# Both row chunks go through an own block's weights together, and the first block comes in four common tiles

**Profiler page.** How to read it: one execution, slowest core, us unless ns; L and a number is a source line. 1 busy time by engine, 2 the same in 40 slices (tenths; PEclk the granted TensorE clock), 3 DMA queues, 4 the chain that set the end, 5 groups by cost and what they waited for, 6 DMA issues and landing times.

```text
span 292.5 us, 4822 instructions; the slowest of 8 cores (291.4 to 292.5 us)
## 1 busy us (share of the span) xinstructions
PE 281.2 (96%) x1411; PEld 235.9 (81%) x1411; DVE 196.3 (67%) x393; ACT 142.8 (49%) x291; POOL 13.3 (5%) x25
## 2 busy tenths in 40 slices
PE   6899998999999999999999999999999999999992
PEld 6798766888888888887888888888888898789881
DVE  2677559788988778768378368547746944728553
ACT  4667499978455445535356057136415524333030
POOL 0000100000000100001001001000100000001100
PEclk9999999999999999999999999999999999999998
DMA  5999983973995643343223323211204004534303
GB/s 140 322 324 334 342 279 106 295 255 118 277 315 187 149 135 111 92 112 126 75 65 110 109 72 110 108 37 39 71 1 146 0 9 195 167 136 154 63 14 129
DMA packets 15256, 42.62 MB, mean 146 GB/s; under 512 B 1920, under 2 KB 2048, under 8 KB 15232
## 3 DMA queue, kind: packets, MB, share of 16 engines
q1 hardware_dynamic: 15088, 42.32, 45.6%
q10 hardware_dynamic: 144, 0.00, 0.0%
HBM read 41.27 MB, written 1.05 MB: 145 GB/s over the span
## 4 chain that ended last, share of the span: by engine, by line
PE 82%; DMA 5%; DVE 3%; ACT 3%; issue 3%; SPq 2%; POOL 1%; DVEq 0%; POOLq 0%; ACTq 0%
PE proj L808 40%; PE proj L683 22%; PE proj L911 7%; DMA kv_sb<-w_blocks 5%; PE ps_state L747 4%; PE proj L854 3%; DVE w_sb L1296 2%; SPq L527 2%; ACT w_sb L1027 1%; PE ps_pair L824 1%; PE ps_pair L828 1%; PE ps_pair L891 1%; PE ps_pair L888 1%; PE ps_turn L731 1%; PE ps_turn L841 1%
## 5 line engine op out<-in xcount | busy, mean ns | idle before, releaser
L808 PE MATMUL proj<-w_sb,x_sb 128*128 128x512 f32 x504 | 120.0, 394 | 0.3 <-ACT tok L1125 0.3
L808 PEld LDWEIGHTS proj<-w_sb,x_sb 128*128 128x128 f32 x504 | 93.1, 188 | 19.5 <-issue 0.5
L683 PE MATMUL proj<-w_sb,x_sb 128*128 128x512 f32 x336 | 79.4, 393 | 1.5 <-DVE w_sb L1296 1.3
L683 PEld LDWEIGHTS proj<-w_sb,x_sb 128*128 128x128 f32 x336 | 62.2, 188 | 15.5 <-issue 2.9
L1101 ACT CAST x_sb<-stage 128x512 fp32r<-128x512 f32 x30 | 18.1, 623 | 39.3 <-DVE stage L1403 37.3
L1432 DVE TENSOR_TENSOR x_sb<-stage,x_sb 128x512 fp32r<-128x512 f32 x30 | 20.2, 686 | 17.9 <-ACT x_sb L1101 17.8
L662 POOL TENSOR_TENSOR rs<-zs,minus_half 128x1 f32<-128x1 f32 x16 | 9.9, 626 | 194.6 <-DVE zs L1367 194.6
L1018 ACT ACTIVATE stage<-stage 128x1024 f32<-128x1024 f32 x14 | 14.9, 1066 | 2.7 <-DMA stage<-x_rows 2.7
L1403 DVE TENSOR_TENSOR stage<-stage,proj 128x512 f32<-128x512 f32 x12 | 8.2, 683 | 11.2 <-PE proj L772 11.2
L1432 DVE TENSOR_TENSOR x_sb<-s_sb,x_sb 128x512 fp32r<-128x512 f32 x12 | 8.3, 692 | 9.0 <-ACT x_sb L1101 8.4
L747 PEld LDWEIGHTS ps_state<-kv_sb 128*128 128x128 f32 x112 | 13.7, 191 | 0.6
(11 more groups left out here) (181 smaller groups left out, 360.5 us busy)
## 6 DMA issues: line engine op xcount, KB each, us to landing
stage<-x_rows SPq DMA_DIRECT2D x17, 512.0 KB, 4.4
stage<-x_turned SPq DMA_DIRECT2D x24, 256.0 KB, 2.8
stage<-w_blocks SPq DMA_DIRECT2D x8, 512.0 KB, 6.3
kv_sb<-w_blocks SPq DMA_DIRECT2D x7, 512.0 KB, 8.5
stage<-w_out_att SPq DMA_DIRECT2D x4, 512.0 KB, 4.5
stage<-w_out_ret SPq DMA_DIRECT2D x4, 512.0 KB, 3.7
biased<-w_pairs SPq DMA_DIRECT2D x3, 512.0 KB, 6.6
stage<-x_turned SPq DMA_DIRECT2D x2, 512.0 KB, 7.2
```

Source lines behind the costliest of these rows:

```text
L683: mm = nc.tensor.matmul(bank[:, 0:width], rows(xp, k), w_part(b, wp, k), start=(first and k == ks[0] and xp + wp == 0), stop=(last and k = ...
L808: mm = nc.tensor.matmul(bank[:, :], left(g, xp)[:, k, :], w_sb[:, RIGHT_SLOT[p], wp, k, :], start=(p in ("P1", "P5", "P2") and k == 0 and ...
```

**Old kernel.**

- times of three runs: 294.49, 295.31, 334.47 us
- profiled execution, time: 294.28 us
- profiled execution, span of its slowest core: 292.5 us (cores 291.4 to 292.5)
- TensorE products busy: 281.2 us, 96%
- VectorE busy: 196.3 us, 67%
- ScalarE busy: 142.8 us, 49%
- chain that ended last: TensorE 82%, DMA 5%, VectorE 3%, ScalarE 3%
- DMA: 42.62 MB, mean 146 GB/s

**Reference program.**

```python
h = rms_norm(x, g_pre)                                  # x: (1, 2048, 1024)
proj = jnp.einsum('bsd,dc->bsc', h, w_in)               # w_in: (1024, 3328)
rq, rk, rv, rg, aq, ak, av, ag = jnp.split(proj, bounds, axis=-1)
ret = retention(rq, rk, rv) * jax.nn.silu(rg)           # 4 heads of 128, chunks of 128, float32
att = swa_sink_attention(aq, ak, av, sinks) * jax.nn.silu(ag)   # 8 heads of 64, 2 kv heads, window 128
out = jnp.einsum('bsc,cd->bsd', jnp.concatenate([ret, att], -1), w_out)
x = x + rms_norm(out, g_post)
```

**Change tried.** The weights of akav and the own rows now share four tiles of 512 KB, ("f", 0) to ("f", 3); tile i holds the weight tiles 2i and 2i+1 and the same k tiles of both own chunks. `AKAV_TURNS` takes the chunk before ("x", 2) in three parts instead of one. From block 2 (ag) to block 5 (rv), `own_block` takes each weight tile for both chunks in turn, with the transposes between pieces. ScalarE's and VectorE's lists are put in another order around it. Block 6 (rk) is as before.

```diff
@@ -51,14 +51,14 @@
 
 COL = {"rq": 0, "rk": 512, "rv": 1024, "rg": 1536, "aq": 2048, "ak": 2560, "av": 2688, "ag": 2816}
 BLOCKS = ["aq", "akav", "ag", "rg", "rq", "rv", "rk"]
-W_PIECES = [2 if b == "akav" else 4 for b in BLOCKS]
+W_PIECES = 4
 
 W_HOME = [(0, 1), (2,), (3, 4), (0, 1), (3, 4), (0, 1), (3, 4)]
 RV, RK = BLOCKS.index("rv"), BLOCKS.index("rk")
 
 
 AKAV = BLOCKS.index("akav")
-UNITS = [(AKAV, OWN), (AKAV, 0), (AKAV, 1)]
+UNITS = [(AKAV, t) for t in range(OWN + 1)]
 UNITS += [(b, t) for b in range(len(BLOCKS)) if b != AKAV for t in range(OWN)]
 OWN_UNITS = len(UNITS)
 BANKED = [u for u in UNITS if u[0] != AKAV]
@@ -118,23 +118,36 @@
 
 FIRST_STEPS = []
 EARLY_LOADS = []
-for _piece, _ks, _per in ((("w", 1, 0), (0, 1), 1), (("o",), (0, 1), 2), (("w", 1, 0), (2, 3), 1), (("o",), (2, 3), 2),
-                          (("x", 2), (0, 1, 2, 3, 4, 5, 6, 7), 4), (("w", 1, 1), (4, 5, 6, 7), 1),
-                          (("o",), (4, 5, 6, 7), 2), (("w", 0, 0), (0, 1), 1), (("w", 0, 1), (2, 3), 1),
-                          (("w", 0, 2), (4, 5), 1), (("w", 0, 3), (6, 7), 1)):
-    FIRST_STEPS += [(_piece, _ks[_i:_i + _per]) for _i in range(0, len(_ks), _per)]
-    EARLY_LOADS.append((_piece, _ks))
-EARLY_LOADS += [("ident", None), (("w", 2, 0), None), (("w", 2, 1), None)]
-
-
-AKAV_TURNS = [(0, (0, 1)), (1, (0, 1)), (0, (2, 3)), (1, (2, 3)), (2, range(KT)), (0, (4, 5)), (1, (4, 5)),
-              (0, (6, 7)), (1, (6, 7))]
+
+
+def first_steps(piece, *steps):
+    EARLY_LOADS.append(piece)
+    FIRST_STEPS.extend((piece, ks) for ks in steps)
+
+
+def first_tile_steps(i):
+    return (2 * i,), (2 * i + 1,), (2 * i, 2 * i + 1)
+
+
+first_steps(("f", 0), *first_tile_steps(0))
+first_steps(("f", 1), *first_tile_steps(1))
+first_steps(("x", 2), (0, 1, 2, 3))
+first_steps(("f", 2), *first_tile_steps(2))
+FIRST_STEPS.append((("x", 2), (4, 5, 6, 7)))
+first_steps(("f", 3), *first_tile_steps(3))
+for _p in range(4):
+    first_steps(("w", 0, _p), (2 * _p,), (2 * _p + 1,))
+EARLY_LOADS += ["ident", ("w", 2, 0), ("w", 2, 1)]
+
+
+AKAV_TURNS = [(0, (0, 1)), (1, (0, 1)), (0, (2, 3)), (1, (2, 3)), (2, (0, 1, 2, 3)), (0, (4, 5)), (1, (4, 5)),
+              (2, (4, 5)), (0, (6, 7)), (1, (6, 7)), (2, (6, 7))]
 
 WARM_UPS = 10
 
 
 PIECES = [("n", 0), ("w", 2, 2), ("w", 2, 3), ("n", 1), ("n", 2)]
-PIECES += [("w", b, p) for b in range(3, len(BLOCKS)) for p in range(W_PIECES[b])]
+PIECES += [("w", b, p) for b in range(3, len(BLOCKS)) for p in range(W_PIECES)]
 PIECES += [("x", 3), ("n", 3), ("h", 2), ("n", 4), ("n", 5)]
 
 
...
@@ -210,12 +223,11 @@
         def by_head(ap):
             return ap.rearrange("p (h n) -> p h n", n=P)
 
-        early_home = {("o",): flat(stage[:, 0:2, :]), ("x", 2): stage[:, 2, :],
+        early_home = {("f", 0): flat(v_own[:, :, :]), ("f", 1): stage[:, 0, :], ("f", 2): flat(biased[:, :, :]),
+                      ("f", 3): stage[:, 1, :], ("x", 2): stage[:, 2, :],
                       ("w", 0, 0): flat(tok[:, :, :]), ("w", 0, 1): flat(q_t[:, :, :]),
-                      ("w", 0, 2): flat(k_t[:, :, :]), ("w", 0, 3): flat(kv_sb[:, 0, :, :]), ("w", 1, 0): flat(v_own[:, :, :]),
-                      ("w", 1, 1): flat(biased[:, :, :]),
-                      ("w", 2, 0): flat(gates[:, 0, :, :]),
-                      ("w", 2, 1): flat(gates[:, 1, :, :])}
+                      ("w", 0, 2): flat(k_t[:, :, :]), ("w", 0, 3): flat(kv_sb[:, 0, :, :]),
+                      ("w", 2, 0): flat(gates[:, 0, :, :]), ("w", 2, 1): flat(gates[:, 1, :, :])}
 
         k_sb, v_sb = kv_sb[:, 0, :, :], kv_sb[:, 1, :, :]
         ak_f, av = akav[:, 0, :, :], akav[:, 1, :, :]
...
@@ -509,22 +510,15 @@
                 return x_turned[ROW_ORDER[chunk], :, :, :].rearrange("h p c -> p h c")
 
             def load_early(i):
-                piece, part = EARLY_LOADS[i]
+                piece = EARLY_LOADS[i]
                 if piece == "ident":
                     sp.dma_start(ident, consts[:, C_IDENT:C_IDENT + P]).then_inc(ident_in, 16)
-                    return
-                if piece[0] == "x":
+                elif piece[0] == "x":
                     sp.dma_start(early_home[piece].rearrange("p (h c) -> p h c", h=2),
                                  turned_rows(piece[1])).then_inc(early_in[i], 16)
-                    return
-                if piece[0] == "o":
-                    raw = x_own[part[0] // 2, :, :] if part[0] < HALF_KT else x_own_late
-                elif piece[1] == AKAV:
-                    raw = w_akav[part[0] // 2, :, :] if part[0] < HALF_KT else w_akav_late
-                else:
-                    raw = source(piece)
-                cols = slice(0, DM) if part is None else tile_cols(piece, part)
-                sp.dma_start(early_home[piece][:, cols], raw).then_inc(early_in[i], 16)
+                else:
+                    raw = first[piece[1], :, :] if piece[0] == "f" else source(piece)
+                    sp.dma_start(early_home[piece], raw).then_inc(early_in[i], 16)
 
             def load(n):
                 before = [m for m in range(n) if HOME[m] == HOME[n]]
@@ -533,9 +527,9 @@
                 elif HOME[n] == 3:
                     sp.wait_ge(warmed, 1)
                 else:
-                    kept = {0: (("o",), (2, 3)), 1: (("o",), (6, 7)), 2: (("x", 2), (4, 5, 6, 7)),
+                    kept = {0: (("f", 1), (2, 3)), 1: (("f", 3), (6, 7)), 2: (("x", 2), (4, 5, 6, 7)),
                             4: (("w", 0, 3), (7,)), 5: (("w", 0, 1), (3,)), 6: (("w", 0, 2), (5,)),
-                            7: (("w", 1, 0), (3,)), 8: (("w", 1, 1), (7,))}[HOME[n]]
+                            7: (("f", 0), (0, 1)), 8: (("f", 2), (4, 5))}[HOME[n]]
                     sp.wait_ge(first_lo, FIRST_STEPS.index(kept) + 1)
                 home = piece_home(n)
                 if PIECES[n][0] == "x":
@@ -689,16 +683,31 @@
                 n = BANKED.index((b, t))
                 if n >= 4:
                     pe.wait_ge(*evacuated(n - 4))
-                for p in range(W_PIECES[b]):
+                for p in range(W_PIECES):
                     if t == 0:
                         pe.wait_ge(split_lo, nth_split(("w", b, p)))
-                    mm = project(own_bank(b, t), b, partial(x_part, t), w_tiles(b, p), SEC, p == 0,
-                                 p == W_PIECES[b] - 1)
+                    mm = project(own_bank(b, t), b, partial(x_part, t), w_tiles(p), SEC, p == 0,
+                                 p == W_PIECES - 1)
                 mm.then_inc(unit_done, 1)
 
+
+
+            def own_block(b, after):
+                for p in range(W_PIECES):
+                    pe.wait_ge(split_lo, nth_split(("w", b, p)))
+                    for k in w_tiles(p):
+                        for t in range(OWN):
+                            n = BANKED.index((b, t))
+                            if k == 0 and n >= 4:
+                                pe.wait_ge(*evacuated(n - 4))
+                            mm = project(own_bank(b, t), b, partial(x_part, t), [k], SEC, k == 0, k == KT - 1)
+                            if k == KT - 1:
+                                mm.then_inc(unit_done, 1)
+                    for n in after.get(p, ()):
+                        turn(n)
+
             def first_tile(b, t, k):
-                x_step = first_step_of(("x", 2) if t == OWN else ("o",), k)
-                w_step = first_step_of(("w", b, k // (KT // W_PIECES[b])), k)
+                x_step, w_step = row_step(t, k), weight_step(b, k)
                 rows = prev_part if t == OWN else partial(x_part, t)
                 width = 2 * P if b == AKAV else SEC
                 for xp, wp in passes:
...
@@ -920,20 +929,11 @@
                 mm = nc.tensor.matmul(ps_state[:, 0:P], v_sb[:, 0, 0:P], v_sb[:, 0, 0:P], start=True, stop=True)
             mm.then_inc(warmed, 1)
             first_units()
-            own_unit(2, 0)
             pe.wait_ge(ident_in, 16)
-            turn(0)
-            own_unit(2, 1)
-            turn(1)
-            own_unit(3, 0)
-            own_unit(3, 1)
-            turn(2)
-            own_unit(4, 0)
-            own_unit(4, 1)
-            own_unit(5, 0)
-            turn(3)
-            own_unit(5, 1)
-            turn(4)
+            own_block(2, {1: [0], 2: [1]})
+            own_block(3, {1: [2]})
+            own_block(4, {})
+            own_block(5, {1: [3], 2: [4]})
             own_unit(6, 0)
             own_unit(6, 1)
             plain("v", 0)
...
@@ -1174,38 +1174,33 @@
             act.wait_ge(gain_in, 16)
             for i in range(len(FIRST_STEPS)):
                 first_high(i)
-            w_high(2, 0)
-            w_high(2, 1)
-            w_high(2, 2)
+            for p in range(W_PIECES):
+                w_high(2, p)
             evacuate(0, 0)
-            w_high(2, 3)
-            evacuate(AKAV, 0)
-            evacuate(AKAV, 1)
             evacuate(0, 1)
-            x_square(2)
+            w_high(3, 0)
+            w_high(3, 1)
```

(155 more changed lines are left out.)

2 lines of the change are left out of this document (removed).

**Estimate beforehand.** TensorE was taken to bound the kernel, with only its idle stretches to win. From 294.9 us the sum took 0.3 and 0.2 off and added 0.2, giving 294.6 us, range 292.5 to 297.5.

**After the run.** About level: a run takes 0.5% more time than it did.

The changed kernel takes 296.36 us in the median (295.55 to 297.85) against 295.07 us for the kernel before in the same comparison: ratio 1.005, 95% interval 1.0033 to 1.0067. It is about 1.4 us slower; by 2% that is "same", but it is clear of noise and on the other side of the forecast. The ratios leave out executions in a slower state of the chip, such as the one of 334.47 us.

What follows compares the result with a forecast made beforehand.

Steps and rivals of the forecast that it cites:

- TensorE bounds the kernel, and only its idle stretches count: Whole kernel: TensorE busy 281.2 of 292.5 us, its products unchanged in number and widths, so only idle stretches can be won.
- The start wins 0 to 0.5 us: First block: stops of 0.82 and 0.32 us go, but ScalarE waits for the whole 512 KB tile; 0 to 0.5 us won.
- The waits of 0.49 and 0.83 us for weights: Fourth block: TensorE's waits for split weights go, since both row chunks together ask for pieces half as often; 1.3 us.
- A new wait of 1.5 to 2 us ahead of the second transpose: Third block, aq: two weight pieces on ScalarE delay the low part to near 40 us; TensorE idles 1.5 to 2 us.
- The later blocks have slack: Blocks after the fourth: slack, though VectorE's postponed gates and combined weights before the first plain chunk may cost some tenths.
- The side of "slower" that was priced: Around 75 to 110 us: late combined weights and loads hold TensorE up several us, giving 302 us; chance of slower 0.05.
- the 0.2 us that the sum adds for VectorE's later gates: Ahead of the first plain chunk: VectorE's postponed gates and combined weights may cost some tenths, entered as + 0.2.

Runs made afterwards that it cites:

- a profile of the old order: Common tiles and new first-block steps kept, own blocks chunk by chunk with the lists of before; against the kernel before, ratio 1.0023 (1.0001 to 1.0044).

**Why the prediction was wrong.**

The prediction was 294.6 us, a gain of 0.3 us; measured was a loss of 0.5% (1.0033 to 1.0067), 296.36 against 295.07 us. The main cause is a later start: the common first tile of 512 KB lets the first product begin 1.9 us later, and the aq products, with all that follows them, 0.5 us later in the mean and 1.2 us later on the latest core. Beside it stands a new wait of 2.1 us ahead of the second transpose of aq, in place of waits of 1.0 us. With only the first block's tiles and steps changed the kernel took 1.0023 (1.0001 to 1.0044) of the time before, with only the order of the own blocks and its lists changed 1.0024 (1.0008 to 1.004). With the old front, and the transpose that had to wait moved behind its block, it took 1.0001 (0.999 to 1.0012): no loss was left, and no gain.

- **TensorE bounds the kernel, and only its idle stretches count: right, with one thing missing.** Products and busy time stayed (281.2 and 280.8 us busy in the mean of the cores), and idle time grew from 10.8 to 12.0 us. What the forecast left out is the rate of the products: behind the longer stop at the start the granted clock fell to 0.50 on six cores of the changed kernel, and on two before. With 16 warm-up products it stayed at 1.00 and aq began no sooner, so by that run this was not what cost the time.
- **The start wins 0 to 0.5 us, since the first product slips by about what the stops give back: wrong, the step that failed.** ScalarE's first weight copy slipped by 2.0 us in the mean and the first product by 1.9 us (5.98 to 7.87 us), while the stretch from there to the first aq product shrank by only 1.4 us (12.6 to 11.2 us). Mean loss 0.5 us, and 1.2 us between the latest cores (19.03 to 20.25 us). The prediction named the reason, that ScalarE starts only when the whole tile is there, and gave it no size. It also read one core, the slowest, whose first product at 6.86 us is the latest of the eight; the mean was 5.98 us. And it did not ask what larger first loads do to the spread between cores: before, ScalarE's start was spread over 0.9 us, after over 2.3 us, and the latest core sets the time.
- **The waits of 0.49 and 0.83 us for weights go: right.** No core of the changed kernel has them.
- **A new wait of 1.5 to 2 us ahead of the second transpose: right in mechanism, a little small, and entered wrongly in the sum.** It was 1.7 to 2.7 us, mean 2.1. Against 1.3 us of waits that go, the forecast's own figures make a loss of 0.2 to 0.7 us; the sum has a gain of 0.2. Measured, waits between 20 and 110 us grew from 1.0 to 2.1 us in the mean, and the stretch from aq to the first rk transpose from 74.9 to 75.4 us: 0.5 us lost. With the transpose moved behind the last piece of its block the ratio was 1.0024 (1.001 to 1.0037) instead of 1.005.
- **The later blocks have slack: right** for waits, as none came up from 50 to 110 us. The side of "slower" that was priced, several us of waiting near 75 to 110 us, did not happen, and the 0.2 us that the sum adds for VectorE's later gates does not show either: from the first rk transpose to the end both kernels take 198.4 to 198.5 us in the mean.

Two single cures of the start were tried, and neither gave the time back. With the first tile in two loads, the first product came 1.5 us sooner and the aq products did not (19.25 against 19.09 us, ratio 1.0055, 1.0032 to 1.0078). With 16 warm-up products instead of 10 the first products ran at 288 instead of 415 ns each and the aq products began within 0.1 us of where they did in the mean (ratio 1.0034, 1.0017 to 1.0052). Only the whole front of before, with small alternating loads of weights and rows, has aq at 18.3 to 18.7 us in the mean. Which landing holds the latest cores is thus not settled; that several near-equal limits stand behind each other fits all of it.

The gain that the unbroken order should have had, about 1 us of waits, did not show even with both losses away, and why stays open. That kernel ran on a chip where the granted clock is 0.81 in two stretches, 22 to 39 us and 54 to 71 us on cores 0 to 3. A clock brought down by the new order would explain it, but on the four cores that set the time the mean clock is 0.976 for it and 0.976 for the kernel before. The other reading is that with such a clock early on the old order has no waits to win: in a profile of the old order with a clock of 0.81 for 15.1 us on four cores, these have no wait between 20 and 110 us, and the other four have 0.5 to 0.75 us. Neither is shown, as the kernel before was profiled only where the clock is 1.00 from 20 to 280 us, and the kernel with both losses away only where it is not.

**What to carry to other kernels.**

At a kernel's start look at every core: a larger first load may feed TensorE more evenly afterwards, but it delays and spreads the moment at which anything can begin, and the latest core pays (1.2 us here for 0.5 us in the mean). When work of two units is merged, look for the small steps that used to have a whole unit to hide in: here a transpose that waits for its forerunner's copy stopped TensorE for 2.1 us, and moving it behind the next piece took the stop away. When a forecast trades one wait for another, subtract the two figures. Before counting on time from filled idle stretches, read the granted clock of both kernels, on every core and on the same chip.

**What the runs showed of the hardware.**

- After a stop of TensorE of 2.5 us, products of 128x256 took 415 ns for several microseconds and then 283 ns. On six cores of that kernel the granted clock reads 0.50 over such products; on this one it reads 1.00, though they start 213 ns apart as on the others, so products and clock have to be read together. In the two kernels of the first comparison, cores whose longest stop at the start was 1.05 us or less kept their clock, those with 1.9 us or more slowed, and of those between, with 1.25 to 1.73 us, some did and some did not. The Trainium skill (TensorE: Matmul & The Clock Gate, "Wait — 56ns, not 53.3ns?") gives a start-to-start time of N / 1.2 GHz for a cold array, an estimate of 213 ns for 256 columns; the trace agrees.
- A stop in the middle can do the same: behind waits of 2.3 to 2.4 us the clock fell to 0.50 at 41 to 43 us on three cores of one execution, and behind waits as long it stayed at 1.00 in another.
- A load of 4 KB, unchanged, landed 3.1 us after its issue when the loads beside it began with 256 KB and 5.1 us when they began with 512 KB (3.5 us with the first tile cut in two).
- The granted clock of 0.81 came and went with the stretch of the program: somewhere from 21 to 42 us in the profiles of all six experiments, from 54 to 75 us in the five with the new block order, and 1.00 from 80 to 280 us, where TensorE is just as busy. Ten microseconds of 128x512 products hold 39 of them at 0.81 and 46 at 1.00.
